# The output projection's last four chunks and the gate's first four taken token group by token group, with norms by group

## The edit

The last four chunks of the output projection and the first four of the gate (chunks 48 to 55) leave the common loop. TensorE takes the four of the output projection for group A, then for B, then for C, and then the four of the gate in the same way; the slots of four chunks come free in the pass of C. Between them stand, group by group, the sum of squares and the turning of hpg, and every group has its own square, root, reciprocal, hp and copy. The gate's group A waits only for its own copy. The turning of htok is taken in two steps, A and B first and C one chunk later. The norm at the end of the kernel is taken by group too; there the products keep their order.

```diff
+SKEW = 4
...
-        HP_BANK, H_BANK = (7, 1, 4), (0, 7, 0)
+        HP_BANK, H_BANK = (7, 1, 2), (0, 7, 0)
...
-        E_HP, LAG = FIRST[S_FF] + 1, 2
+        E_HP, LAG = FIRST[S_FF] + SKEW, 2
...
+            def square_of_sums(s, norm, g):
+
+                done(act, s, g)
+                square(norm, g, acc(s, g))
+
+            def turned_out(g):
+
+                act.wait_ge(hp_t, g + 1)
+                nc.scalar.activation(by_tile(xf[:, :, GN * g:GN * g + GN], SUBS), by_quad(ps[:, HP_BANK[g]], SUBS), ACT.Copy
+                                     ).then_inc(xf_ready, 1)
...
-                squares_of_sums(S_OUT, N_MIX)
-                root_of(N_MIX, MIX_SUM)
-                for g in OWNS:
-                    act.wait_ge(hp_t, g + 1)
-                    nc.scalar.activation(by_tile(xf[:, :, GN * g:GN * g + GN], SUBS), by_quad(ps[:, HP_BANK[g]], SUBS), ACT.Copy
-                                         ).then_inc(xf_ready, 1)
+                square_of_sums(S_OUT, N_MIX, A)
+                root_of(N_MIX, MIX_SUM, A)
+                square_of_sums(S_OUT, N_MIX, B)
+                root_of(N_MIX, MIX_SUM, B)
+                turned_out(A)
+                square_of_sums(S_OUT, N_MIX, C)
+                turned_out(B)
+                root_of(N_MIX, MIX_SUM, C)
+                turned_out(C)
...
-                squares_of_sums(S_DOWN, N_Y)
-                root_of(N_Y, Y_SUM)
+                for g in OWNS:
+                    square_of_sums(S_DOWN, N_Y, g)
+                    root_of(N_Y, Y_SUM, g)
...
-                    if g == A:
-                        pe.wait_ge(xf_ready, 3)
...
+            def products(c, groups):
+
+                s_ = SET_OF[c]
+                n, last = WIDTH[s_], DEPTH[s_] - 1
+                shared = s_ < S_OUT
+                pe.wait_ge(landed[c % RING], 16 * (c // RING + 1))
+                for i in range(PER[s_]):
+                    k = (c - FIRST[s_]) * PER[s_] + i
+                    for g in groups:
+                        if k == 0:
+                            region_free(s_, g)
+                        if s_ == S_OUT and k == AT and g == A:
+                            pe.wait_ge(conv_done, 3)
+                        if s_ == S_DOWN and k in H_TILE:
+                            pe.wait_ge(h_ready, 3 * H_TILE.index(k) + g + 1)
+                        opens = k == 0 and region(s_, g)[1] == 0
+                        if s_ == S_KV:
+                            at = i * 2 * KV
+                            mm = nc.tensor.matmul(acc(s_, g), operand(s_, g, k), ring[:, c % RING, at:at + 2 * KV],
+                                                  start=k == 0, stop=k == last)
+                            continue
+                        for j in range(QUADS):
+                            at = (i * QUADS + j) * n
+                            mm = nc.tensor.matmul(acc(s_, g)[GN * j:GN * j + GN], operand(s_, g, k), ring[:, c % RING, at:at + n],
+                                                  start=opens, stop=k == last, skip_group_check=shared)
+                        if k == last and g < C and s_ != S_KV:
+                            mm.then_inc(early_done, 1)
+                if groups[-1] >= C:
+                    mm.then_inc(chunk_used, 1)
+
+            def hp_turned(g):
+
+                pe.wait_ge(hpg_ready, g + 1)
+                for i in range(SUBS):
+                    mm = turned(ps[:, HP_BANK[g], P * i:P * i + P], hpg[:, g, P * i:P * i + P])
+                mm.then_inc(hp_t, 1)
+
+            def out_to_gate():
+
+                tail = range(FIRST[S_FF] - SKEW, FIRST[S_FF])
+                head = range(FIRST[S_FF], FIRST[S_FF] + SKEW)
+                for c in tail:
+                    products(c, (A,))
+                for c in tail:
+                    products(c, (B,))
+                    if c == tail[1]:
+                        sum_squares(N_MIX, MIX_SUM, A)
+                for c in tail:
+                    products(c, (C,))
+                    if c == tail[1]:
+                        sum_squares(N_MIX, MIX_SUM, B)
+                        hp_turned(A)
+                for c in head:
+                    products(c, (A,))
+                    if c == head[0]:
+                        hp_turned(B)
+                    if c == head[1]:
+                        sum_squares(N_MIX, MIX_SUM, C)
+                for c in head:
+                    products(c, (B,))
+                    if c == head[1]:
+                        hp_turned(C)
+                for c in head:
+                    products(c, (C,))
...
+                    if c == FIRST[S_FF] - SKEW:
+                        out_to_gate()
+                    if FIRST[S_FF] - SKEW <= c < FIRST[S_FF] + SKEW:
+                        continue
+                    products(c, OWNS + (PREVS if s_ == S_KV else ()))
...
-                    if c == FIRST[S_OUT + 1] - 1:
-                        sum_squares(N_MIX, MIX_SUM)
-                        for g in OWNS:
-                            pe.wait_ge(hpg_ready, g + 1)
-                            for i in range(SUBS):
-                                mm = turned(ps[:, HP_BANK[g], P * i:P * i + P], hpg[:, g, P * i:P * i + P])
-                            mm.then_inc(hp_t, 1)
...
-                        if c == FIRST[S_FF + 2 * i + 2] + LAG:
-                            for g in OWNS:
+                        at = c - FIRST[S_FF + 2 * i + 2] - LAG
+                        if 0 <= at <= 1:
+                            for g in (OWNS[0:C], OWNS[C:])[at]:
...
-                sum_squares(N_Y, Y_SUM)
+                for g in OWNS:
+                    sum_squares(N_Y, Y_SUM, g)
...
+            def gained(s_, norm, which, g):
+
+                done(dve, s_, g)
+                dve.wait_ge(squared, COLS[norm][0] + g + 1)
+                nc.vector.tensor_tensor(zg[:, g], acc(s_, g), gain[:, which], ALU.mult).then_inc(zg_ready, 1)
...
-                gained(S_OUT, N_MIX, G_POST_MIX)
-                inverse(N_MIX)
-                for g in OWNS:
-                    dve.wait_ge(zg_ready, 3)
+                for g in OWNS:
+                    gained(S_OUT, N_MIX, G_POST_MIX, g)
+                    inverse(N_MIX, g)
+                    dve.wait_ge(zg_ready, g + 1)
...
-                gained(S_DOWN, N_Y, G_POST_FFN)
-                inverse(N_Y)
-                dve.wait_ge(zg_ready, 6)
-                for g in OWNS:
+                for g in OWNS:
+                    gained(S_DOWN, N_Y, G_POST_FFN, g)
+                    inverse(N_Y, g)
+                    dve.wait_ge(zg_ready, 3 + g + 1)
```

More of the change, by code:

```diff
@@ L277, in build_program @@
         E_QT, E_KVT, E_S, E_SD, E_P, E_PV, E_PD, E_PVD, E_UT, E_BT = 9, 13, 15, 18, 21, 25, 27, 29, 31, 37
-        E_HP, LAG = FIRST[S_FF] + 1, 2
+        E_HP, LAG = FIRST[S_FF] + SKEW, 2
         N_OWN, N_PREV, N_MIX, N_HP, N_Y = range(5)
         COLS = [(0, 3), (3, GROUPS), (GROUPS, GROUPS + 3), (GROUPS + 3, GROUPS + 6), (GROUPS + 6, GROUPS + 9)]
-        SQUARED = [3, GROUPS, GROUPS + 3, GROUPS + 6, GROUPS + 9]
+        ROOTS = [1, 2, 3, 6, 7]
         def scale_of(norm, g):
@@ L375, in square, with root_of @@
                 nc.scalar.activation(junk[:], of, ACT.Square, accum_out=ss[:, at:at + 1]).then_inc(squared, 1)
-            def root_of(norm, bank):
+            def root_of(norm, bank, g=None):
                 lo, hi = COLS[norm]
-                act.wait_ge(sums_done, norm + 1)
+                if g is not None:
+                    lo, hi = lo + g, lo + g + 1
+                act.wait_ge(sums_done, ROOTS[norm] + (g or 0))
                 nc.scalar.activation(root[:, lo:hi], ps[:, bank, lo:hi], ACT.Sqrt, bias=eps[:], scale=1.0 / D).then_inc(root_ready, 1)
[L383 to L389, removed]
+            def square_of_sums(s, norm, g):
[5 more added lines that the diff above has]
+                                     ).then_inc(xf_ready, 1)
             with working(act):
@@ L404, in _ @@
                 load_table(ACT.Exp)
-                act.wait_ge(rstd_ready, N_OWN + 1)
+                act.wait_ge(rstd_ready, ROOTS[N_OWN])
                 for g in OWNS:
@@ L472, in _ @@
                 load_table(ACT.Sigmoid)
-                act.wait_ge(rstd_ready, N_HP + 1)
+                act.wait_ge(rstd_ready, ROOTS[N_HP])
                 for i, n in enumerate(FF_WIDTHS):
@@ L499, in region_free @@
                     if g == A:
-                        pe.wait_ge(root_ready, N_PREV + 1)
+                        pe.wait_ge(root_ready, ROOTS[N_PREV])
                     if g in PREVS:
@@ L531, in operand, with sum_squares @@
                 return of[:, k, GN * g:GN * g + GN]
-            def sum_squares(norm, bank):
+            def sum_squares(norm, bank, g=None):
                 lo, hi = COLS[norm]
-                pe.wait_ge(squared, SQUARED[norm])
+                if g is not None:
+                    lo, hi = lo + g, lo + g + 1
+                pe.wait_ge(squared, hi)
```

(13 more changed lines are left out.)

## The program it belongs to

```python
mix = jnp.concatenate([a, c], axis=-1) @ w_out            # output projection, 2048 x 2048
hp = hp + rms_norm(mix, norm_post_mix)                     # norm N_MIX
hp = hp + rms_norm(swiglu(rms_norm(hp, norm_pre_ffn), w_gate, w_up, w_down),
                   norm_post_ffn)                          # norms N_HP, N_Y; D_FF = 5632

def rms_norm(x, g):
    return x * lax.rsqrt(jnp.mean(x * x, axis=-1, keepdims=True) + RMS_EPS) * g
def swiglu(x, wg, wu, wd):
    return (jax.nn.silu(x @ wg) * (x @ wu)) @ wd
```

## Baseline

| what | value |
|---|---|
| median of three runs | 557.86 us (557.49 to 558.39) |
| the profiled execution: time, span | 557.81 us, 556.0 us |
| TensorE (PE) busy | 529.6 us, 95% |
| VectorE (DVE), ScalarE (ACT) busy | 50.2 us, 48.9 us |
| mean granted clock of the working cores | 0.981 to 0.985 |
| weight loads (q1) | 195.57 MB, 89.0% of 16 engines' span |
| a 1 MB weight load, issue to landing | 7.9 us |
| TensorE idle before the turning of htok | 1.0 us, ended by ACT h_op |
| TensorE idle before its products with xt | 5.3 us, ended by the weights' DMA |

### One profiled run, no edit

How to read it: one execution, slowest core, us unless ns; L and a number is a source line. 1 busy time by engine, 2 the same in 40 slices (tenths; PEclk the granted TensorE clock), 3 DMA queues, 4 the chain that set the end, 5 groups by cost and what they waited for, 6 DMA issues and landing times.

```text
span 556.0 us, 12083 instructions; the slowest of 8 cores (7.4 to 556.0 us)
## 1 busy us (share of the span) xinstructions
PE 529.6 (95%) x5751; PEld 202.8 (36%) x5751; DVE 50.2 (9%) x96; ACT 48.9 (9%) x125; POOL 15.0 (3%) x27
## 2 busy tenths in 40 slices
PE   4699999999999799999999999999999999999994
PEld 3263356656533232332323323234444333233231
DVE  1030004410200220010010010010000100000003
ACT  3210012300100130010001010001100100000001
POOL 4001300000000000000000000000000000000000
PEclk9799999999999969999999999999999999999998
DMA  7999999889999939999999999999999999999601
GB/s 287 414 420 370 362 421 420 324 339 346 380 374 375 409 115 389 405 368 416 420 413 343 390 421 394 304 313 316 415 407 421 421 421 421 420 419 421 279 1 57
DMA packets 29616, 199.51 MB, mean 359 GB/s; under 512 B 3515, under 2 KB 3725, under 8 KB 8960
## 3 DMA queue, kind: packets, MB, share of 16 engines
q1 hardware_dynamic: 28368, 195.57, 89.0%
q0 software_dynamic: 1056, 2.96, 1.5%
q10 hardware_dynamic: 144, 0.22, 0.1%
HBM read 197.24 MB, written 1.50 MB: 357 GB/s over the span
## 4 chain that ended last, share of the span: by engine, by line
PE 93%; DMA 3%; DVE 1%; ACT 1%; SPq 1%; issue 0%; DVEq 0%
PE ps L571 84%; PE ps L566 5%; DMA ring<-in_weights 3%; PE ps L492 2%; DVE hp L862 0%; DVE hpg L865 0%; PE ps L666 0%; PE ps L650 0%; PE ps L655 0%; ACT h_op L482 0%; PE ps L629 0%; DVE y_sb L883 0%; DVE zg L762 0%; ACT junk L375 0%; SPq L267 0%
## 5 line engine op out<-in xcount | busy, mean ns | idle before, releaser
L571 PE MATMUL ps<-ring,xf 128*32 128x512 f32 (+1 forms) x2304 | 230.1, 562 | 0.8 <-ACT xf L466 0.8
L571 PEld LDWEIGHTS ps<-ring,xf 128*32 128x32 f32 x2304 | 75.1, 111 | 153.3 <-issue 153.3
L571 PE MATMUL ps<-ring,h_op 128*32 128x512 f32 x1056 | 113.7, 592 | 0.0
L571 PE MATMUL ps<-ring,xt 128*32 128x256 f32 x1536 | 89.5, 390 | 5.3 <-DMA ring<-in_weights 5.3
L571 PEld LDWEIGHTS ps<-ring,xt 128*32 128x32 f32 x1536 | 49.6, 113 | 41.1 <-DMA ring<-in_weights 6.0
L571 PEld LDWEIGHTS ps<-ring,h_op 128*32 128x32 f32 x1056 | 34.2, 110 | 78.3 <-issue 78.3
L571 PE MATMUL ps<-ring,mix 128*32 128x512 f32 x384 | 41.6, 592 | 0.0
L566 PE MATMUL ps<-ring,xt 128*32 128x512 f32 x224 | 27.8, 594 | 0.0
L571 PEld LDWEIGHTS ps<-ring,mix 128*32 128x32 f32 x384 | 12.4, 110 | 27.9 <-issue 27.7
L762 DVE TENSOR_TENSOR zg<-ps,gain 128x512 f32<-128x512 f32 x6 | 4.0, 688 | 148.6 <-PE ps L571 148.5
L482 ACT ACTIVATE h_op<-ps 128x512 f32<-128x512 f32 (+1 forms) x9 | 4.7, 560 | 135.2 <-PE ps L492 135.2
(11 more groups left out here) (127 smaller groups left out, 118.3 us busy)
## 6 DMA issues: line engine op xcount, KB each, us to landing
ring<-in_weights SPq DMA_DIRECT2D x160, 1024.0 KB, 7.9
ring<-in_narrow SPq DMA_DIRECT2D x32, 768.0 KB, 6.4
x_q<-in_x_in SPq DMA_DIRECT2D x1, 1024.0 KB, 14.3
x_q<-in_x_in SPq DMA_DIRECT2D x1, 768.0 KB, 5.5
gain<-in_gains POOLq DMA_DIRECT2D x1, 768.0 KB, 14.6
bias<-bias_rows POOLq DMA_DIRECT2D x2, 384.0 KB, 9.8
out_y_q<-y_sb SPq DMA_DIRECT2D x3, 256.0 KB, 2.1
kc<-in_cache_k POOLq DMA_DIRECT2D x1, 256.0 KB, 7.6
```

What stands on the lines that cost most here:

```text
L571: mm = nc.tensor.matmul(acc(s_, g)[GN * j:GN * j + GN], operand(s_, g, k), ring[:, c % RING, at:at + n], start=opens, stop=k == last, skip ...
```

## Expected

TensorE, 95% busy, was taken to bound the kernel. Gains of 8.3 us in the middle and 1.0 at htok, less 0.5 at the end, made 8.8 us; taking 8.6 gave 549.3 us, range 547.8 to 551.4.

## Measured

New time over old: 0.9843, so faster.

The kernel after takes 549.23 us (548.91 to 549.67, four runs) against 558.12 us before, a ratio of 0.9843 (95% interval 0.9829 to 0.9857): 8.9 us or 1.6% faster, where 549.3 us had been predicted. The profiled execution's span is 547.5 us against 556.0 us.

The account below looks back on a forecast made before the run.

Parts of the forecast that it names:

- The sum: Whole kernel: 8.3 us in the middle plus 1.0 at htok less 0.5 at the end, 8.8 us faster, taken as 8.6.
- The middle: Output projection into gate: 11.2 us lost there before, less 1.7 and 1.2 us of work that stays, net 8.3 us.
- the gap: Between the output projection's last product and the gate's first: 8.66 us, to be filled with products of other groups.
- half-speed stretch: Start of the gate: some 5.0 us of products run at half speed and lose another 2.5 us.
- three turnings: Turnings of hpg before the gate: they stay on TensorE and cost 1.7 us at full clock.
- three sums: Sum matmuls between projection and gate: they stay on TensorE at 0.40 us each, 1.2 us.
- No wait left: Projection into gate: each group's chain hides behind 7.0 us of other groups' products, so TensorE never waits.
- The clock: Projection into gate: the granted clock, which fell to 0.50 before, should stay at 1.00.
- The ring: Weight slots: four chunks held for two passes (7.0 us) starve nothing, with about 11 of 13 chunks loaded.
- The turning of htok: Before htok's turning: two steps should remove most of the 1.0 us wait; 1.0 us is counted.
- The end: After the last product: norm by group makes a chain of about 5.0 us against 4.49, so 0.5 us lost.

## Looking back

### Why the prediction was right, and where one step missed

**The main cause, shown.** In the kernel before, TensorE ran no product for 8.66 us behind the output projection, while ScalarE and VectorE normed all three groups. It idled for 4.9 us of them (1.53 us before the sum, 2.08, 0.27 and 0.27 us before the turnings, 0.78 us before the gate), and its granted clock fell to 0.50 and stayed there for the gate's first 5 us. Running the last four chunks of the projection and the first four of the gate group by group puts that chain behind products. With the old order of products put back, and all else of the change kept, the kernel took 557.52 us against 558.20 us before; with the change it took 549.23 us. The norms by group are a condition, since a group's chain can't run ahead while its sum waits for all three groups (read from the program, not run apart), and no gain of themselves.

**The sum.** The prediction was 549.3 us. A mark that both kernels pass ahead of the change is the turning of zb, at 153.59 us before and 154.07 us after (the profiled execution after was 0.48 us late by then). Chain of waits before, then after, in pieces (start us, us, what; x is records):

```profile
153.59 0.81 PE ps L492 x6
...
207.50 85.11 PE ps L571 x792
292.61 0.60 PE ps L492 x4
293.21 0.02 issue
293.23 0.61 ACT h_op L482
293.84 0.14 issue
293.97 0.63 PE ps L492 x4
```

```profile
154.07 0.81 PE ps L502 x6
...
190.11 0.50 PE ps L502 x4
190.60 2.71 PE ps L572 x24
193.32 0.59 PE ps L502 x4
193.90 1.00 PE ps L572 x8
194.90 0.31 PE ps L547 x2
195.21 3.57 PE ps L572 x32
198.78 0.59 PE ps L502 x4
...
284.93 1.02 PE ps L502 x8
```

| stretch | before | after | gain | predicted |
|---|---|---|---|---|
| turning of zb to the first turning of htok | 292.61 - 153.59 = 139.02 | 284.93 - 154.07 = 130.86 | 8.16 | 8.3 |
| from there to the last product | 548.61 - 292.61 = 256.00 | 540.15 - 284.93 = 255.22 | 0.78 | 1.0 |
| last product to the last y_sb | 4.49 | 4.51 | -0.02 | -0.5 |
| sum | | | 8.92 | 8.8 |

The medians moved by 8.9 us, and the terms of the prediction add up to 8.8. That the time came out within 0.1 us is in part luck: 8.6 us was taken off 557.86 us, and the kernel before measured 558.12 us beside the one after.

**The middle: right, by terms that were each a little off.** The prediction took the gap and the half-speed stretch behind it as the gain, less three turnings and three sums that stay: 8.3 us. The gap is 8.66 us. The half-speed stretch was taken as 2.5 us; the gate's first two chunks took 207.11 - 199.25 = 7.86 us where two cost 5.16 us at full clock (85.11 us for 792 records, so 2.58 us for the 24 of a chunk): 2.7 us. The three turnings cost 0.50 + 0.59 + 0.59 = 1.68 us, as predicted. The three sums cost 0.31 us each in TensorE's stream and not 0.40. That leaves 8.66 + 2.70 - 1.68 - 0.93 = 8.75 us, and 8.16 were measured. The rest is a term that the prediction lacked: each return from a sum or a turning to the products costs some 0.13 us (24 records take 2.71 us, not 2.58; 32 take 3.57, not 3.44; 8 take 1.00, not 0.86). The new order has five such returns, 0.65 us, and the old one's is within the 2.7 us; that makes 8.10 us.

**No wait left: right.** The prediction saw each group's chain hidden behind two passes of other groups, 7.0 us. Group A's copy ended 1.0 us before TensorE came to it. One piece of the chain was taken too long: root, reciprocal, hp and hpg were put at 2.8 us, and took 188.23 - 186.26 = 1.97 us for group A after. That hurt nothing, since it left more room. With two chunks on either side TensorE waited 1.8 us in pieces of at most 0.8 us and the kernel took 551.27 us, 2.0 us more than with four. So two chunks are too few and four are enough; three were not run.

**The clock: right, and its share was measured.** The prediction had the clock stay at 1.00 once the gap is gone. Busy time by stretch in the kernel before (PE first, the granted clock third from the end):

```profile
190.00:192.00 2.00, 0.59 (x8) 0.00 (x0) 1.85 (x3) 1.31 (x4) 0.00 (x0) 1.00 1.02 418
192.00:194.00 2.00, 0.39 (x2) 0.30 (x2) 1.09 (x3) 0.33 (x2) 0.00 (x0) 1.00 0.99 418
194.00:196.00 2.00, 1.15 (x5) 0.75 (x5) 1.97 (x4) 0.26 (x1) 0.00 (x0) 0.56 0.92 389
```

TensorE was busy for 0.59 and 0.39 us of two stretches of 2 us, and the clock fell in the next. With products that nobody reads put into the gap and the same chain, it stayed at 1.00, and the kernel before took 555.11 us against 558.20 us. So 3.1 us of the 8.9 are the clock's price: the gate's first 48 records took 5.36 us and not 7.93, and the rest was won in the gap, where a turning took 0.66 us and not 1.12. The other 5.8 us are, by the difference, what the filled gap still cost (5.0) and the turning of htok (0.8). The Trainium skill, "TensorE: Matmul & The Clock Gate", section "What's actually happening", says that a clock gate lets pulses through by how busy TensorE has been recently, and that the levels are 1.2 and 2.4 GHz. By that rule the clock should stay up once TensorE is kept busy there, and both traces in which it is (the filled gap and the changed order) agree: 1.00 in every stretch of 2 us from 186 to 200 us, against 0.50 from 196 us on before.

**The ring: right.** The prediction had the four held slots starve nothing. They slowed the DMA twice (its share was 0.26 and 0.24 from 186 to 190 us, 0.26 and 0.54 from 200 to 204 us) and no product waited: in the chain of the kernel after, from the turning of zb at 154.07 us to the last product, stand only products, sums and turnings.

**The turning of htok: right in kind, 0.2 us too large.** The prediction took the whole wait of 1.0 us as the gain. Turning A and B first and C one chunk later removes the three waits for ScalarE's copy: a round takes 1.02 + 0.59 = 1.61 us where it took 294.60 - 292.61 = 1.99 us. But it has one return to the products more, at 0.13 us, so 3 x (0.38 - 0.13) = 0.75 us are left, and 0.78 were measured. With this part and the norm at the end undone and the rest of the change kept, the kernel took 549.83 us, 0.6 us more than with all of it.

**The end: the step that missed.** The prediction took the norm by group at the kernel's end as 0.5 us slower (a chain of 5.0 us), because ScalarE would square one group only behind the root of the one before. It is 4.51 us, and 4.50 us with that norm undone. So the term of 0.5 us was nothing, and the path was another: behind the first root it runs through VectorE and not through ScalarE. Timeline after:

```profile
540.51 0.26 ACT L384 ACTIVATE root<-ps,eps 128x1 f32<-128x1 f32 x1 [1.31 <-PE ps L547]
540.66 0.59 ACT L376 ACTIVATE junk<-ps 128x512 f32<-128x512 f32 x1
...
541.00 0.75 DVE L932 SCALAR_TENSOR_TENSOR y_sb<-zg,rstd,hp 128x512 f32<-128x512 f32 x1
...
541.67 0.68 DVE L811 TENSOR_TENSOR zg<-ps,gain 128x512 f32<-128x512 f32 x1
...
542.46 0.75 DVE L932 SCALAR_TENSOR_TENSOR y_sb<-zg,rstd,hp 128x512 f32<-128x512 f32 x1
...
543.13 0.68 DVE L811 TENSOR_TENSOR zg<-ps,gain 128x512 f32<-128x512 f32 x1
543.13 0.26 ACT L384 ACTIVATE root<-ps,eps 128x1 f32<-128x1 f32 x1 [0.47 <-PE ps L547]
543.73 0.15 DVE L804 RECIPROCAL rstd<-root 128x1 f32<-128x1 f32 x1
543.91 0.75 DVE L932 SCALAR_TENSOR_TENSOR y_sb<-zg,rstd,hp 128x512 f32<-128x512 f32 x1
```

ScalarE's roots start 1.31 us apart (540.51, 541.82 and 543.13 us), which is less than square 0.8, sum 0.4 and root 0.27 added up, since the next square starts 0.15 us behind the root's start, before the root ends. The Trainium skill, "ScalarE: Activation LUTs", section "What ACT_TABLE_LOAD costs", says that back-to-back ACTIVATEs overlap by about 93 ns; these rows agree, with 540.51 + 0.26 - 540.66 = 0.11 us. VectorE takes y_sb of one group, then zg, reciprocal and y_sb of the next, without idle time, and its y_sb start 1.46 us apart. C's root is done at 543.39 us, and its reciprocal comes behind zg at 543.73 us. That makes 0.85 + 2 x 1.46 + 0.75 = 4.5 us. The prediction doesn't show how its 5.0 us were added up, so which of its terms was too large stays open.

### What to carry to other kernels

Where all token groups meet in a norm, run the last weight chunks ahead of it and the first behind it group by group, and take enough chunks that a group's chain fits behind the passes of the others: 3.6 us passes hid it here, 1.8 us passes left 1.8 us of waits, and nothing between was run. Splitting the norm into groups was worth nothing where no products of another group stood beside it. In the price of a gap count the stretch at half clock behind it, and in the price of interleaving count every return to the products.

### What the runs showed of the hardware

- Each return from a 128x128 turning or a sum to a run of 128x512 products cost some 0.13 us beyond the inserted work (2.71 us for 24 records against 2.58).
- The clock fell in a gap behind an idle time of 1.53 us, a sum of 0.39 us, and within an idle time of 2.08 us (0.56 in the stretch from 194 to 196 us, 0.50 behind it). With the old order of products and norms by group it fell behind idle times of 0.93 and 0.75 us and within one of 1.53 us, with a sum and a turning between (0.70 from 194 to 196 us). It did not fall where TensorE waited for 0.78, 0.21 and 0.78 us within 7.2 us (the kernel with two chunks on either side).
- ScalarE began a square of 128x512 0.15 us after the start of a root of 0.26 us: the two overlap by 0.11 us, so adding up their durations gives too much.
